# Zero-filling two DRAM buffers: twenty pieces in the weight queue against two whole transfers on ScalarE's queue

## The chip, the cores and the metric

The kernel runs on one core of a Trainium2 chip. The metric is the device time of one execution in microseconds; the table below gives the median of three runs. The engines are TensorE (PE), VectorE (DVE), ScalarE (ACT), GpSimd (POOL) and SyncE (SP). SP, ACT and POOL each have a queue from which they issue DMAs; all DMAs run on the same 16 DMA engines.

## The reference

One inference step of a two-layer decoder with 256 prompt tokens and 8 x 4 sample tokens (288 rows of 1024, float32). Each layer is a mixing sublayer (a gated spatial mixer, a pooling mixer and cross-attention into a memory) and a channel sublayer. Layer 0 has a dense SwiGLU, layer 1 routes each token to 2 of 8 experts:

```python
def swiglu(x, wg, wu, wd):
    return (jax.nn.silu(x @ wg) * (x @ wu)) @ wd

def moe_swiglu(x, w_router, wg, wu, wd):
    xf = x.reshape(-1, D_MODEL)
    logits = xf.astype(jnp.float32) @ w_router.astype(jnp.float32)
    vals, idx = lax.top_k(logits, TOP_K)
    wts = jax.nn.softmax(vals, axis=-1)
    gates = jnp.sum(jax.nn.one_hot(idx, N_EXPERTS, dtype=jnp.float32) * wts[..., None], axis=1)
    out = jnp.zeros(xf.shape, jnp.float32)
    for e in range(N_EXPERTS):
        out = out + gates[:, e:e + 1] * swiglu(xf, wg[e], wu[e], wd[e]).astype(jnp.float32)
```

## The kernel before, in words

**The weight stream.** All large weights lie in DRAM as one stream of chunks of 128 rows x 2048 float32 (1 MB), in the order of use. SP loads chunk c into `raw`, a ring of 6 slots (`load_chunk`, L286). ScalarE copies it to `whi` (rounded to fp32r, `split_hi`, L293), and VectorE takes the difference `wlo` (`split_lo`, L297); these two rings have 3 slots. TensorE makes each product of three matmuls, hi x hi, hi x lo and lo x hi (`mm3`, L309 to L311), and raises `chunk_used`. Load c waits until `lo_ready` says that chunk c - 6 has been split. Chunks 0 to 17 are those of the memory keys and values and of layer 0's mixer. Chunks 18 to 39 (`C_UP` = 18, `UP_CH` = 22) are the dense gate and up weights, one chunk for each of 22 blocks f of the hidden width; then come 12 chunks for the dense down product, 14 for layer 1's mixer and 336 for the experts.

**The dense up stage.** For block f TensorE (`up`, called with f, and `first_up` for f = 0 within the transposes of `turn`) computes gate and up of block f from chunk 18 + f. It waits for `lo_ready` of the chunk and for `H_out` at least f + 1, where `H_out` starts at 2: block f needs the hidden values of block f - 2 done. ScalarE, per block: the split of chunk 20 + f, then the silu of block f (`sg`, L636) once chunk 18 + f is used. VectorE, per block: the `wlo` of chunk 20 + f, then three operations that make `HT_hi`, `hf` and `HT_lo` (L957 to L960). Ahead of this loop both have turned the normalised rows, ScalarE in `turn_hi` (`hT_hi`, L526) and VectorE in `turn_lo` (`hT_lo`, L801). Each engine's instructions run in their written order.

**The two DRAM buffers.** `x_slots` holds 8 x 384 rows of 1024 float32, the normalised token rows sorted by expert; `y_slots` holds 7 x 128 rows of expert results and a last block of 128 rows that stands for "no result". The experts' stage reads slots to which no token was sent, so `x_slots` is filled with zeros, and so is the last block of `y_slots`; the other rows of `y_slots` are written whole by `save_y` ahead of the gather. The zeros come from `zero`, an SBUF tile of 128 x 256 float32 that GpSimd sets first, read again and again; each piece of a fill is 1 KB. Before, `fill` (L275) issues these on SP, 160 rows behind each of the loads of chunks 18 to 35, then 192 rows and the 128 of `y_slots`. Each fill raises `zero_filled` by 16. GpSimd waits for all of them before it scatters the rows of `xm` into `x_slots` (L479). ScalarE's own DMAs are `rows_e` from `x_slots` (L728) and `y_slots` from `y_rows` (L707), once for each of seven experts; SP's queue is q1 in the profile, ScalarE's q10, GpSimd's q0.

Of the kernel before, what the change touches and what calls it, by code (L numbers as in the profile page):

```python
# [27 lines left out]
D, SEQ, DEPTH, NREQ, REQT = 1024, 256, 2, 8, 4  # L28
# [4 lines left out]
FF, NE, FFE = 2816, 8, 3584  # L33
EPS = 1e-6
P = 128
# [7 lines left out]
RAWS, SPL = 6, 3  # L43
# [3 lines left out]
UP_CH = NF  # L47
# [13 lines left out]
FAR = 8192.0  # L61
SLOTS = MAX_ROUNDS * P
Y_ROWS = (NE - 1) * P
FILL = NE * SLOTS // (UP_CH - UP_CH % RAWS) // 32 * 32
FILL_LEFT = NE * SLOTS - FILL * (UP_CH - UP_CH % RAWS)
SETTLES = 7
NEVER = -3.0e38
NORMS = 8
# [26 lines left out]
def build(nc, io):  # L95
# [3 lines left out]
    with ctx:  # L99
# [19 lines left out]
        zero = sb("zero", [P, 256])  # L119
        x_slots = nc.dram_tensor("x_slots", [NE * SLOTS, D], F, kind="Internal").ap()  # L120
        y_slots = nc.dram_tensor("y_slots", [Y_ROWS + P, D], F, kind="Internal").ap()
# [116 lines left out]
        for width in (W_POOL, W_SP, W_SPS, G_V, S_POOL):  # L238
# [27 lines left out]
        zero_filled, x_spread, rows_in, y_saved, got_in = (  # L266
            sem(n) for n in ("zero_filled", "x_spread", "rows_in", "y_saved", "got_in"))
# [1 line left out]

        block = ctx.enter_context(nc.Block())  # L270

        def fill(eng, rows, n):

            blank = zero.rearrange("p (a d) -> p a d", a=1)
            eng.dma_start(rows.rearrange("r (b d) -> (r b) d", b=4).rearrange("(p a) d -> p a d", p=P),  # L275
                          blank.to_broadcast([P, n // 32, D // 4])).then_inc(zero_filled, 16)


        FILLS = UP_CH // RAWS * RAWS + 2

        def load_chunk(sp, c, slot):

            c, row = c
            if not (isinstance(c, int) and c < RAWS):
                sp.wait_ge(lo_ready, c - RAWS + 1)
            sp.dma_start(raw[:, slot, :], io["stream"][bass.ds(row * P, P), :]).then_inc(raw_full[slot], 16)  # L286

        def split_hi(act, c, lap, slot):

            act.wait_ge(raw_full[slot], 16 * lap + 16)  # L290
            if not (isinstance(c, int) and c < SPL):
                act.wait_ge(chunk_used, c - SPL + 1)
            nc.scalar.activation(whi[:, slot % SPL, :], raw[:, slot, :], ACT.Copy).then_inc(hi_ready, 1)  # L293
# [6 lines left out]
        def hi_static(act, *cs):  # L300
            for c in cs:
                split_hi(act, c, c // RAWS, c % RAWS)
# [36 lines left out]
        @block.sync  # L339
        def _(sp):  # L340
            sp.dma_start(const[:, 0:N_FIRST], io["const"][:, 0:N_FIRST]).then_inc(first_in, 16)
            for t in range(2):
                sp.dma_start(mem[:, t, :], io["mem"][t * P:(t + 1) * P, :]).then_inc(mem_in[t], 16)
            for c in (0, 1):
                load_chunk(sp, (c, c), c)
            sp.dma_start(x[:, 0:2, :], io["x_prompt"].rearrange("(t p) d -> p t d", p=P)).then_inc(x_in, 16)
            sp.dma_start(x[0:NS, 2, :], io["x_sample"]).then_inc(x_in, 16)
            for c in range(2, RAWS):
                load_chunk(sp, (c, c), c % RAWS)
            sp.dma_start(const[:, N_FIRST:], io["const"][:, N_FIRST:]).then_inc(const_in, 16)  # L350
            sp.dma_start(table[:, :], io["table"][0]).then_inc(table_in, 16)
            sp.dma_start(state[:, :], io["state"][0]).then_inc(state_in, 16)
            for c in range(RAWS, C_UP):
                load_chunk(sp, (c, c), c % RAWS)
            sp.wait_ge(S["zero_set"], 1)
            with nc.sync.Fori(0, UP_CH // RAWS) as i:
                for j in range(RAWS):
                    c = C_UP + RAWS * i + j
                    load_chunk(sp, (c, c), (C_UP + j) % RAWS)
                    fill(sp, x_slots[bass.ds((RAWS * i + j) * FILL, FILL), :], FILL)  # L360
            for c in range(C_UP + UP_CH // RAWS * RAWS, C_DOWN):
                load_chunk(sp, (c, c), c % RAWS)
            fill(sp, x_slots[NE * SLOTS - FILL_LEFT:NE * SLOTS, :], FILL_LEFT)
            fill(sp, y_slots[Y_ROWS:Y_ROWS + P, :], P)
            with nc.sync.Fori(0, DOWN_CH // RAWS) as i:
                for j in range(RAWS):
                    c = C_DOWN + RAWS * i + j
                    load_chunk(sp, (c, c), (C_DOWN + j) % RAWS)
            for c in range(C_MIX1, C_MIX1 + 2):
                load_chunk(sp, (c, c), c % RAWS)  # L370
            sp.wait_ge(S["x_dense"], KD + 2)
            sp.dma_start(table[:, :], io["table"][1]).then_inc(table_in, 16)
            sp.dma_start(state[:, :], io["state"][1]).then_inc(state_in, 16)
            for c in range(C_MIX1 + 2, C_MOE):
                load_chunk(sp, (c, c), c % RAWS)
            sp.wait_ge(S["dT_done"], 4 * DEPTH)
            sp.dma_start(g_rows, io["g_moe"]).then_inc(gain_in, 16)
            for c in range(C_MOE, C_MOE + RAWS):
                load_chunk(sp, (c, c), c % RAWS)
            sp.wait_ge(S["rounds_ok"], 1)  # L380
            n_rounds = nc.sync.value_load(rounds[0:1, 0:1], min_val=1, max_val=MAX_ROUNDS)
            with nc.sync.Fori(0, n_rounds) as r:
                done = nc.sync.snap(1 >> r)
                with nc.sync.Fori(done, ROUND_CH // RAWS) as i:
                    for j in range(RAWS):
                        row = C_MOE + RAWS * i + j
                        load_chunk(sp, (row + ROUND_CH * r, row), (C_MOE + j) % RAWS)
            sp.dma_start(g_rows, io["g_final"]).then_inc(gain_in, 16)
            for t in range(3):
                out = io["y_prompt"][t * P:(t + 1) * P, :] if t < 2 else io["y_sample"]  # L390
                sp.wait_ge(S["fin_out"], t + 1)
                sp.dma_start(out, xm[0:ROWS[t], t, :]).then_inc(final_stored, 16)
            sp.wait_ge(final_stored, 16 * 3)
            sp.wait_ge(stored, 16 * (MEM_STORES + DEPTH * LAYER_STORES))
# [3 lines left out]
        def _(pool):  # L398
# [70 lines left out]
            link(nc.gpsimd.tensor_scalar(xm[:, 1, :], x[:, 1, :], rstd[:, N_FFN, 1:2], None, ALU.mult))  # L469
            nc.gpsimd.tensor_tensor(xm[:, 1, :], xm[:, 1, :], g_rows, ALU.mult).then_inc(S["xm_tile1_out"], 1)  # L470

            pool.wait_ge(zero_filled, 16 * FILLS)
            pool.wait_ge(S["xm_out"], 2)
            pool.wait_ge(S["xm_tile1_out"], 1)
            pool.wait_ge(S["to_row_out"], 1)
            for j in range(2):
                for t in range(3):
                    r = ROWS[t]
# [27 lines left out]
        def _(act):  # L506
# [50 lines left out]
            for l in range(DEPTH):  # L557
# [68 lines left out]
                turn_hi(l, G_FFN, NT)  # L626

                if l == 0:
                    act.sem_inc(y_saved, 16)
                    with nc.scalar.Fori(0, NF // RAWS) as i:  # L630
                        for j in range(RAWS):
                            c = C_UP + 2 + RAWS * i + j
                            at = C_UP + 2 + j
                            split_hi(act, c, i + at // RAWS, at % RAWS)
                            act.wait_ge(chunk_used, C_UP + RAWS * i + j + 1)
                            nc.scalar.activation(sg[:, j % 2, :], bank[2 + 2 * (j % 2)][:, 0:NT], ACT.Silu)\  # L636
                                .then_inc(S["silu_out"], 1)
                    for f in range(NF // RAWS * RAWS, NF):
                        hi_static(act, C_UP + 2 + f)
                        act.wait_ge(chunk_used, C_UP + f + 1)  # L640
                        nc.scalar.activation(sg[:, f % 2, :], bank[2 + 2 * (f % 2)][:, 0:NT], ACT.Silu)\
                            .then_inc(S["silu_out"], 1)
                    act.sem_inc(S["yT_out"], 2)
                    for i in range(DOWN_CH // RAWS):
                        for what in (2, 3, "y0", 4, "y1", 5, 6, "y2", 7, "y3"):
                            if isinstance(what, int):
                                hi_static(act, C_DOWN + RAWS * i + what)
                                continue
                            j = int(what[1])
                            if 4 * i + j == KD - 1:  # L650
                                act.wait_ge(S["x_dense"], KD)
                                sum_squares(x[:, :, 0:D - 2 * P], N_MIX, signal=False)
                            if j % 2:
                                act.wait_ge(chunk_used, C_DOWN + RAWS * i + 3 * (j + 1) // 2)
                            else:
                                act.wait_ge(S["yT_done"], 2 * i + j // 2 + 1)
                            nc.scalar.activation(yT[:, j % 2, :], bank[6 + j % 2][:, 0:NT], ACT.Copy)\
                                .then_inc(S["yT_out"], 1)


            for t in range(3):
                r = ROWS[t]
# [1231 lines left out]
```

## Time and profile before

| | |
|---|---|
| median of 3 runs | 1576.85 us (1572.63 to 1579.97) |
| the profiled execution | 1572.63 us, span 1570.9 us |
| TensorE busy | 1486.8 us, 95% of the span |
| VectorE, ScalarE busy | 1167.1 us (74%), 956.5 us (61%) |
| DMA | 456.83 MB, mean 291 GB/s |
| mean granted clock of TensorE | 0.979 |

The span is the time from the first to the last instruction in the trace; the execution's own time is somewhat longer. Times in rows are microseconds from the start of the span. A busy TensorE is not TensorE at its peak: matmuls are pipelined and overlap in the rows.

### The profile page before, as it was taken

Reading aid. Unit: us, or ns where it says so; the run is one execution under the profiler, and the core shown is the slowest. Engines: PE = TensorE matmul, PEld = TensorE weight load, DVE = VectorE, ACT = ScalarE, POOL = GpSimd, SP = SyncE. Lnnn points to the kernel's source line nnn. Section 1 sums busy time; section 2 is a strip of 40 time slices with the busy share of each in tenths; the row PEclk is TensorE's granted clock in tenths of the full one; section 3 lists DMA queues with packets and bytes.
Section 4 is the critical chain, followed back from the end, with each engine's and each line's share of the span. In section 5 each row is a group of like instructions: output and inputs, shape, how many; then the busy total and the mean of one; then the engine's idle time right before and its main releaser. Section 6 shows DMA issues by size and latency. Waiting matters only on the chain.

```text
span 1570.9 us, 21544 instructions
## 1 busy us (share of the span) xinstructions
PE 1486.8 (95%) x7632; PEld 1240.1 (79%) x7632; DVE 1167.1 (74%) x1058; ACT 956.5 (61%) x925; POOL 79.4 (5%) x105
## 2 busy tenths in 40 slices
PE   4899899999799869999999999999999999999996
PEld 3687699999687547888888888888888887888774
DVE  3636465554455358888888889888889889889997
ACT  4444354333354237777777777777777777777774
POOL 2011000000201030000000000000000000000011
PEclk9999899999799979999999999999999999999999
DMA  9335577642442238999999999999999999999992
GB/s 356 141 136 176 174 256 232 210 172 81 188 167 96 81 126 332 366 361 398 364 373 389 375 362 386 383 370 379 363 373 379 379 371 379 365 368 357 403 378 90
DMA packets 77097, 456.83 MB, mean 291 GB/s; under 512 B 7649, under 2 KB 20863, under 8 KB 25455
## 3 DMA queue, kind: packets, MB, share of 16 engines
q1 hardware_dynamic: 73086, 442.64, 75.2%
q10 hardware_dynamic: 2016, 7.34, 1.2%
q0 software_dynamic: 1952, 6.28, 1.0%
q8 instruction: 27, 0.44, 0.1%
q14 instruction: 16, 0.12, 0.0%
HBM read 434.63 MB, written 21.88 MB: 291 GB/s over the span
## 4 chain that ended last, share of the span: by engine, by line
PE 87%; DVE 5%; ACT 3%; issue 2%; POOL 1%; ACTq 0%; DMA 0%; DVEq 0%; POOLq 0%; SPq 0%
PE bank L309 28%; PE bank L311 27%; PE bank L310 27%; ACT whi L293 2%; DVE wlo L297 2%; PE bank L1643 2%; PE bank L1289 1%; ACT junk L517 1%; DVE x L1135 0%; DVE hT_lo L801 0%; ACT hT_hi L526 0%; DVE xn L794 0%; PE bank L1416 0%; PE bank L1621 0%; DVE stage L910 0%
## 5 line engine op out<-in xcount | busy, mean ns | idle before, releaser
L297 DVE TENSOR_TENSOR wlo<-raw,whi 128x2048 fp32r<-128x2048 f32 x402 | 920.7, 2292 | 204.9 <-ACT whi L293 192.9
L293 ACT ACTIVATE whi<-raw 128x2048 fp32r<-128x2048 f32 x402 | 768.8, 1915 | 164.7 <-PE bank L311 163.7
L309 PE MATMUL bank<-whi,gT_hi 128*128 128x512 f32 x896 | 364.4, 407 | 2.6 <-DVE gT_lo L1140 2.6
L310 PE MATMUL bank<-wlo,gT_hi 128*128 128x512 f32 x896 | 354.0, 395 | 0.0
L311 PE MATMUL bank<-whi,gT_lo 128*128 128x512 f32 x896 | 353.4, 394 | 0.0
L311 PEld LDWEIGHTS bank<-whi,gT_lo 128*128 128x128 f32 x896 | 169.2, 189 | 39.7
L309 PEld LDWEIGHTS bank<-whi,gT_hi 128*128 128x128 f32 x896 | 169.1, 189 | 36.6 <-issue 2.8
L310 PEld LDWEIGHTS bank<-wlo,gT_hi 128*128 128x128 f32 x896 | 169.7, 189 | 34.2
L309 PE MATMUL bank<-whi,eT_hi 128*128 128x512 f32 x448 | 174.7, 390 | 1.9 <-DVE eT_lo L1155 1.9
L311 PE MATMUL bank<-whi,eT_lo 128*128 128x512 f32 x448 | 175.3, 391 | 0.0
L310 PE MATMUL bank<-wlo,eT_hi 128*128 128x512 f32 x448 | 174.6, 390 | 0.0
L309 PE MATMUL bank<-whi,hT_hi 128*128 128x512 f32 (+4 forms) x304 | 112.4, 370 | 12.3 <-DVE hT_lo L801 7.4
L309 PE MATMUL bank<-hT_hi,whi 128*128 128x288 f32 x384 | 117.8, 307 | 1.8 <-DVE hT_lo L801 1.8
L697 ACT ACTIVATE eT_hi<-bank 128x256 fp32r<-128x256 f32 x112 | 43.1, 385 | 123.7 <-PE bank L1643 123.7
L311 PE MATMUL bank<-hT_hi,wlo 128*128 128x288 f32 x384 | 115.3, 300 | 0.0
L310 PE MATMUL bank<-hT_lo,whi 128*128 128x288 f32 x384 | 115.3, 300 | 0.0
L311 PE MATMUL bank<-whi,hT_lo 128*128 128x512 f32 (+4 forms) x304 | 108.7, 358 | 0.0
L310 PE MATMUL bank<-wlo,hT_hi 128*128 128x512 f32 (+4 forms) x304 | 108.6, 357 | 0.0
L309 PEld LDWEIGHTS bank<-whi,eT_hi 128*128 128x128 f32 x448 | 84.1, 188 | 20.9 <-issue 1.5
L310 PEld LDWEIGHTS bank<-wlo,eT_hi 128*128 128x128 f32 x448 | 84.1, 188 | 17.9
L311 PEld LDWEIGHTS bank<-whi,eT_lo 128*128 128x128 f32 x448 | 84.1, 188 | 17.7
L526 ACT ACTIVATE hT_hi<-bank,const 128x288 fp32r<-128x288 f32 (+1 forms) x64 | 31.4, 494 | 89.9 <-PE bank L1289 89.3
(218 smaller groups left out, 1465.5 us busy)
## 6 DMA issues: line engine op xcount, KB each, us to landing
raw<-in_stream SPq DMA_DIRECT2D x402, 1024.0 KB, 7.0
x_slots<-zero SPq DMA_DIRECT2D x18, 640.0 KB, 9.9
rows_e<-x_slots ACTq DMA_DIRECT2D x7, 512.0 KB, 7.6
y_slots<-y_rows ACTq DMA_DIRECT2D x7, 512.0 KB, 8.7
table<-in_table SPq DMA_DIRECT2D x2, 896.0 KB, 14.3
const<-in_const SPq DMA_DIRECT2D x1, 1192.0 KB, 21.7
stage<-in_mem SPq DMA_DIRECT2D x2, 512.0 KB, 3.9
x<-in_x_prompt SPq DMA_DIRECT2D x1, 1024.0 KB, 11.0
```

Source lines behind the costliest of these rows:

```text
L293: nc.scalar.activation(whi[:, slot % SPL, :], raw[:, slot, :], ACT.Copy).then_inc(hi_ready, 1)
L297: nc.vector.tensor_tensor(wlo[:, slot % SPL, :], raw[:, slot, :], whi[:, slot % SPL, :].bitcast(F), ALU.subtract).then_inc(lo_ready, 1)
L309: nc.tensor.matmul(out, a_hi, b_hi, start=start, stop=False, **kw)
L310: nc.tensor.matmul(out, a_hi, b_lo, start=False, stop=False, **kw)
L311: return nc.tensor.matmul(out, a_lo, b_hi, start=False, stop=stop, **kw)
L517: last = nc.scalar.activation(junk[0:r, 0:src.shape[-1]], src[0:r, t, :], ACT.Square, accum_out=ss[0:r, n, t:t + 1])
L526: nc.scalar.activation(hT_hi[:, k, 0:n_tok], bank[k % 2][:, 0:n_tok], ACT.Copy, scale=gains[:, l, which, k:k + 1]).then_inc(turned_hi, 1)
L697: nc.scalar.activation(eT_hi[:, s % 2, :, :].rearrange("p a b -> p (a b)"), bank[4 + s % 2][:, 0:256], ACT.Copy).then_inc(S["eT_hi_out"], 1)
L1289: last = T.transpose(bank[k % 2][:, t * P:t * P + r], xn[0:r, t, k * P:(k + 1) * P], ident[0:r, 0:r])
L1643: last = T.transpose(bank[4 + s % 2][:, b * P:(b + 1) * P], eh[:, s % 2, b * P:(b + 1) * P], ident)
```

## The change

The helper `fill` and its twenty calls on SP go, and SP's wait for `zero_set` with them. In ScalarE's program, behind `turn_hi` of layer 0's channel sublayer and ahead of its first split in the up stage, stand a wait for `zero_set` and two DMAs: all 3072 rows of `x_slots`, and all 1024 rows of `y_slots` (before, its last 128). GpSimd waits for 32 of `zero_filled`, two transfers.

```diff
-FILL = NE * SLOTS // (UP_CH - UP_CH % RAWS) // 32 * 32
-FILL_LEFT = NE * SLOTS - FILL * (UP_CH - UP_CH % RAWS)
...
-        def fill(eng, rows, n):
-
-            blank = zero.rearrange("p (a d) -> p a d", a=1)
-            eng.dma_start(rows.rearrange("r (b d) -> (r b) d", b=4).rearrange("(p a) d -> p a d", p=P),
-                          blank.to_broadcast([P, n // 32, D // 4])).then_inc(zero_filled, 16)
-
-
-        FILLS = UP_CH // RAWS * RAWS + 2
...
-            sp.wait_ge(S["zero_set"], 1)
             with nc.sync.Fori(0, UP_CH // RAWS) as i:
                 for j in range(RAWS):
                     c = C_UP + RAWS * i + j
                     load_chunk(sp, (c, c), (C_UP + j) % RAWS)
-                    fill(sp, x_slots[bass.ds((RAWS * i + j) * FILL, FILL), :], FILL)
             for c in range(C_UP + UP_CH // RAWS * RAWS, C_DOWN):
                 load_chunk(sp, (c, c), c % RAWS)
-            fill(sp, x_slots[NE * SLOTS - FILL_LEFT:NE * SLOTS, :], FILL_LEFT)
-            fill(sp, y_slots[Y_ROWS:Y_ROWS + P, :], P)
...
-            pool.wait_ge(zero_filled, 16 * FILLS)
+            pool.wait_ge(zero_filled, 32)
...
                 turn_hi(l, G_FFN, NT)
 
                 if l == 0:
+                    act.wait_ge(S["zero_set"], 1)
+                    blank = zero.rearrange("p (a d) -> p a d", a=1)
+                    nc.scalar.dma_start(x_slots.rearrange("(p a) (b d) -> p (a b) d", p=P, b=4),
+                                        blank.to_broadcast([P, NE * SLOTS // P * 4, D // 4])).then_inc(zero_filled, 16)
+                    nc.scalar.dma_start(y_slots.rearrange("(p a) (b d) -> p (a b) d", p=P, b=4),
+                                        blank.to_broadcast([P, 4 * NE, D // 4])).then_inc(zero_filled, 16)
                     act.sem_inc(y_saved, 16)
```

## Rows read from the trace of the kernel before

**Rows 1.** The page, part 1: busy time, share of the span, instructions.
```profile
PE 1486.8 (95%) x7632; PEld 1240.1 (79%) x7632; DVE 1167.1 (74%) x1058; ACT 956.5 (61%) x925; POOL 79.4 (5%) x105
```

**Rows 2.** Windows: length, busy time of PE, PEld, DVE, ACT, POOL; PE clock, DMA share, GB/s.
```profile
215.00:260.00 45.00, 45.00 (x341) 45.00 (x340) 25.29 (x29) 18.18 (x16) 0.00 (x0) 1.00 0.92 276
203.00:370.00 167.00, 166.60 (x1253) 165.79 (x1252) 91.01 (x99) 64.48 (x57) 0.00 (x0) 1.00 0.67 221
590.00:1500.00 910.00, 906.40 (x4064) 737.41 (x4062) 813.59 (x580) 675.00 (x549) 5.78 (x4) 1.00 0.97 372
```

**Rows 3.** Waits of PE from 195 to 370 us: total, times, longest.
```profile
PE bank L309 <- ACTq L643: 0.2, 1, 0.2
```

**Rows 4.** Timeline of ACT: start, duration, line, operation [idle before, releaser].
```profile
196.32 1.28 ACT L293 ACT_TABLE_LOAD   x1
197.62 1.92 ACT L293 ACTIVATE whi<-raw 128x2048 fp32r<-128x2048 f32 x1
...
204.39 0.41 ACT L636 ACTIVATE sg<-bank 128x288 f32<-128x288 f32 x1 [1.33 <-PE bank L311]
...
242.63 0.41 ACT L636 ACTIVATE sg<-bank 128x288 f32<-128x288 f32 x1 [4.16 <-PE bank L311]
```

**Rows 5.** Timeline of DVE from 199 to 203 us.
```profile
199.57 2.29 DVE L297 TENSOR_TENSOR wlo<-raw,whi 128x2048 fp32r<-128x2048 f32 x1 [2.71 <-ACT whi L293]
...
202.71 0.46 DVE L960 TENSOR_TENSOR HT_lo<-hf,HT_hi 128x288 f32 x1
```

**Rows 6.** Timeline of SP's queue from 165 us: start and duration of each issue.
```profile
174.78 0.34 SPq L286 DMA_DIRECT2D raw<-in_stream  x1
...
202.04 0.34 SPq L286 DMA_DIRECT2D raw<-in_stream  x1
```

**Rows 7.** Instructions on x_slots: ns min/median/max, first and last start.
```profile
L275 SPq DMA_DIRECT2D x_slots<-zero x19: 561/561/706, 124.5 to 279.5; - x19
...
L728 ACTq DMA_DIRECT2D rows_e<-x_slots x7: 356/361/3521, 605.8 to 1327.9; - x7
L479 POOL DMA_INDIRECT x_slots<-xm,to_row x6: 858/1518/2434, 573.0 to 583.0; - x6
```

**Rows 8.** Waits of PE from 600 to 615 us.
```profile
PE bank L309 <- DVE eT_lo L1155: 0.9, 1, 0.9
```

**Rows 9.** Issues of the tile state: ns min/median/max, start.
```profile
L352 SPq DMA_DIRECT2D state<-in_state x1: 1794/1794/1794, 7.7 to 7.7; - x1
L373 SPq DMA_DIRECT2D state<-in_state x1: 444/444/444, 407.6 to 407.6; - x1
```

**Rows 10.** Window of the last two fills; the last number is GB/s.
```profile
285.50:287.00 1.50, 1.50 (x13) 1.50 (x13) 0.00 (x0) 0.00 (x0) 0.00 (x0) 1.00 1.09 387
```

**Rows 11.** DMA queues from 585 to 589 us: packets, MB, share of 16 engines.
```profile
q1 hardware_dynamic: 152, 1.11, 66.1%
q0 software_dynamic: 154, 0.57, 34.5%
```

**Rows 12.** Timeline of ACT's queue near 1088 us.
```profile
1087.98 0.36 ACTq L728 DMA_DIRECT2D rows_e<-x_slots  x1
```

**Rows 13.** Timeline of SP's queue near 1089 us.
```profile
1089.11 0.33 SPq L286 DMA_DIRECT2D raw<-in_stream  x1
```

**Rows 14.** DMA queues from 1087.98 to 1090 us.
```profile
q1 hardware_dynamic: 118, 0.85, 100.2%
```

**Rows 15.** DMA queues from 1090.7 to 1091.4 us.
```profile
q10 hardware_dynamic: 65, 0.27, 94.2%
q1 hardware_dynamic: 10, 0.02, 6.2%
```

**Rows 16.** Windows around the start of the transposes of the up stage.
```profile
178.50:182.60 4.10, 0.07 (x1) 0.01 (x1) 2.83 (x4) 0.72 (x2) 1.59 (x4) 0.78 0.81 258
186.00:191.00 5.00, 5.00 (x20) 4.18 (x20) 1.04 (x2) 1.00 (x2) 0.00 (x0) 0.50 0.00 0
191.00:196.00 5.00, 5.00 (x34) 4.17 (x33) 1.55 (x3) 1.70 (x4) 0.00 (x0) 1.00 0.00 0
```

## The prediction

> **What bounds the kernel now.** I read the page first, then the stretch around the edit, then the DMA queues. The page shows TensorE busy for 95% of the span [rows 1]. For the dense up stage I asked the windows: from 203 to 370 us TensorE is busy 166.60 of 167 us at full clock, while the DMA engines are busy for 0.67 of the time [rows 2]. The waits of TensorE from 195 to 370 us are three, 0.2 us each, none for a DMA; the first stands for them [rows 3]. So the stage is TensorE's, the fills that are there now hide behind it completely, and taking them out of SP's queue gives nothing back. What the change can do is delay TensorE.
>
> Three margins decide that. First, ScalarE: it ends the last hT_hi at 196.3, loads a table, splits chunk 20 (whi, 197.62), loads the next table and makes the first silu [rows 4]; VectorE's chain behind it ends with HT_lo at 202.71 + 0.46 = 203.17 [rows 5]. TensorE needs both for the third pair of up blocks (f = 2), which it starts when the block before ends; the silu that is released by that end starts at 204.39 [rows 4]. ScalarE's margin is therefore 204.3 - 203.2 = 1.1 us. Second, the weights: SP issues load 25 at 174.78 and load 26 only at 202.04, because load c waits for the lo part of chunk c - 6 [rows 6]. So when the fill starts, chunks 18 to 25 are on chip. TensorE starts chunk 26 when the silu of chunk 25 is released: 242.6 [rows 4]. From load 26's issue there are 40 us until TensorE wants it. Third, the end of the fills: the first reader is the scatter of GpSimd, whose first instruction (L479) starts at 573.0 [rows 7].
>
> **What is removed.** Nineteen fills of x_slots and one of y_slots leave SP's queue. They cost SP 0.56 to 0.71 us each [rows 7] in a queue that mostly waits for lo_ready, and no one waits for their landing: 0 us. That TensorE never waits for a load excludes a larger gain from this part.
>
> **What is added on ScalarE's queue.** Two issues between turn_hi and the first split. Every instruction of ScalarE after them is queued behind: the table load, the split of chunk 20, the silu; and VectorE and TensorE wait for these. An issue like these takes 0.56 to 0.71 us on SP. But the first DMA that ScalarE issues in this program, at 605.80, took 3.52 us; the others of that line took 0.36 [rows 7]. I take that as the cost of the first use of this queue, which moves to the new first DMA. So 3.52 + 0.64 (the middle of SP's two values) = 4.2 us; bounds 1.2 (two issues of SP's kind) and 7.0 (both as long as a first use). Minus the margin: TensorE is 3.1 us late at f = 2, next to nothing at the lower bound. In return the stall at 605.80 goes: TensorE waited 0.9 us there [rows 8], **-0.9**.
>
> Does ScalarE have to wait until the descriptors of 12.6 MB are made? The issue time says no as far as the trace goes: 1 MB loads in 128 pieces of 8 KB take 0.34 [rows 6], 640 KB in 640 pieces of 1 KB 0.56 [rows 7]: five times the pieces, 0.22 us more. One issue did wait: the first one of state, last of the fourteen that SP issues in the first 8 us, took 1.79 us where the second took 0.44 [rows 9]. The change puts only two transfers on the queue, but each far longer. I take no wait, and keep the other as a rival.
>
> **Where the bytes go.** This is the term that decides. x_slots is 3072 rows of 4 KB, 12.58 MB; y_slots is now filled whole, 1024 rows, 4.19 MB where it was 0.52. Together 16.8 MB, 16384 pieces of 1 KB. With nothing but fills running (285.5 to 287) the engines moved 387 GB/s [rows 10]: 43.4 us. The lower bound of the rate is the mean of 215 to 260 with loads between, 276 GB/s [rows 2]: 61 us.
>
> Do the weight loads slip in between? The queues q1 (SP) and q10 (ScalarE) answer it. From 585 to 589 GpSimd's q0 and SP's q1 both had work, and the engines took 154 packets of one and 152 of the other: in turn [rows 11]. ScalarE's q10 does not share like this. Its transfer was issued at 1087.98 [rows 12], SP's next load at 1089.11 [rows 13]. Until 1090 q1 alone ran, with 100.2%, finishing a load issued before [rows 14]; then from 1090.7 to 1091.4 q10 had 94.2% and q1 6.2% [rows 15]. So transfers of SP and ScalarE are served in the order of their issue. Then load 26, issued at about 206, stands behind the whole 16.8 MB.
>
> The sum for that: x_slots is issued at 196.3, done at 199.8, its packets start at about 200.2; 200.2 + 43.4 = 243.6. Load 26 follows: 1.05 MB at the 372 GB/s of the expert stage [rows 2] is 2.8, and I estimate 0.5 for its completion: 246.9. Split and lo take from 197.62 to 201.86 now [rows 4, 5], 4.2: TensorE can start at 251.1 instead of 242.6, **+8.5 us** (the 3.1 us above lie inside it). Its idle gap is 251.1 - (242.6 + 3.1) = 5.4 us. In the trace a gap of about 4.1 us (178.5 to 182.6) was followed by a clock of 0.50 (1.2 GHz) up to 191 and 1.00 (2.4 GHz) after that [rows 16]: 8.4 us of work at half rate, 4.2 us lost. I add **+4.2** (bounds 0 and 4.2). Loads 27 and later arrive each 2.8 us, against the 6.37 TensorE takes for a chunk ((242.63 - 204.39) / 6, [rows 4]), so the loss happens once. With -0.9: +11.8 us. The profiled execution took 1572.63 (1570.9 of span and 1.7 around it), the lowest of three with a median of 1576.85; 1572.6 + 11.8 = 1584.4, and against the median 1576.85 + 11.8 = **1588.6 us**.
>
> The Trainium skill ("DMA: Bandwidth & Descriptors", section "Queues, rings and completion order") says that each engine goes round-robin between its queue rows, a packet of some 9 to 17 descriptors at a time. By that rule load 26 would be served in turns with the fill and arrive in time, and the result would be the first rival below. The rows of q0 and q1 agree with it; those of q1 and q10 don't show it, though 8 rows of a transfer per engine could also be one such turn.
>
> **Rivals.**
> *The queues take turns, and the fill hides.* A load then needs at most half of the engines' time for itself: twice 2.8 us is 5.6, under the 6.37 a chunk lasts. What stays is ScalarE's 3.1 - 0.9 = +2.2: 1579. For it: q0 and q1 share in this way. Against it: rows of q10. It decides as soon as load 26 lands before about 238. This is the rival on the other side (not slower).
> *ScalarE is held until the pieces are made.* If its queue goes on only when x_slots is through (12.58 MB at 387 GB/s, 32.5 us from 200.2), the table load moves from 196.3 to 232.7, 36.4 us; minus the margin 1.1, plus 4.2 for the clock, minus 0.9: +38.6. If both are waited for (243.6): +49.5. The middle is +44, 1621. For it: the 1.79 us of state. Against it: issue time does not grow with size in any other row. The Trainium skill ("Perfetto Trace Analysis", section "DMA Instruction — HWDGE (DVE, Sync)") says that the sequencer is busy until all descriptors are made, and its diagram lets a buffer fill first; by that rule this rival would come true, and no row of the trace has a transfer of this size.
> *The order holds and sustained writes are slower.* At 276 GB/s the fill ends 17.4 us later: +29, 1606. No stretch of fills alone lasts longer than 2 us in the trace, so this stays open.
> *Faster.* Only the 0.9 us at 605.80 could be won, if the first use costs nothing at 196: 1576. A gain over 0.5% has no place in the profile.
>
> **How the numbers follow.** Chances: order of issue, fill at 300 to 390 GB/s 0.48; order with a slower fill 0.10; turns 0.22; ScalarE held 0.15; anything faster 0.05. The forecast is the first, 1588.6; its own range (0 to 4.2 for the clock, 3.5 or 0.6 for the first use, 43 to 56 us of fill) is 1582 to 1601. The range of all reaches down to the turns with a spread of the median, 1575, and up to the slow fill, 1608; ScalarE held lies above it. A change of 0.5%, 7.9 us, is about what a measurement of this kernel can tell from none. Slower by more: 0.15 + 0.10 + most of 0.48 (a part stays under +7.9 if the clock keeps up) = 0.65. Within 0.5%: 0.22 + 0.08 = 0.30. Faster: 0.05.
>
> **What would show it.** In the profile after: two issues on ScalarE's queue near 196, the first about 3.5 us, the second 0.6; the issue at 605 then 0.36; q10 alone in the stretch 202 to 243; load 26 landing near 247 and one TensorE wait of 5 to 6 us near 246, released by wlo or whi of a chunk, with the clock at 0.5 behind it. Wrong if q1 packets run among the fill's (turns), if an issue on ScalarE's queue takes tens of microseconds (held), or if the wait is above 10 us (slower writes).

## The result, and the profile after

| | before | after |
|---|---|---|
| median | 1576.93 us (4 runs, 1572.63 to 1579.97) | 1604.58 us (4 runs, 1601.8 to 1605.46) |
| ratio | | 1.0174, 95% interval 1.0147 to 1.0201 |
| the profiled execution | 1572.63 us | 1607.63 us, span 1605.9 us |
| mean granted clock of TensorE | 0.979 | 0.970 |

The change makes the kernel slower by 27.65 us in the medians. The forecast was slower by 11.8 us, 1588.6. The measured time lies inside the range of 1575 to 1608, but the mechanism is not the one forecast.

The page of the kernel after, part 1, against [rows 1]: TensorE has nearly the same work in a longer span.

```profile
PE 1493.6 (93%) x7632; PEld 1245.8 (78%) x7632; DVE 1166.7 (73%) x1058; ACT 956.6 (60%) x925; POOL 81.7 (5%) x105
```

The timeline of ACT around the place of the change (start, duration, line, operation, then the idle time before it; ACTq marks the issue of a DMA); it answers to [rows 4]:

```profile
203.20 0.68 ACTq L617 DMA_DIRECT2D x_slots<-zero  x1
203.92 28.51 ACTq L619 DMA_DIRECT2D y_slots<-zero  x1
232.78 1.28 ACT L283 ACT_TABLE_LOAD   x1 [29.09 <-issue]
234.07 1.91 ACT L283 ACTIVATE whi<-raw 128x2048 fp32r<-128x2048 f32 x1
237.30 0.41 ACT L628 ACTIVATE sg<-bank 128x288 f32<-128x288 f32 x1
```

This is the whole result in two lines. The larger fill was issued in 0.68 us. The issue of the one behind it, a third of its size, lasted 28.51 us, and the table load, the split of chunk 20 and the silu stood behind it for 29.09 us. The waits of PE, as in [rows 3], show what that cost:

```profile
PE bank L299 <- DVE HT_lo L952: 27.9, 1, 27.9
```

The releaser is HT_lo, as the prediction had it for f = 2. 29.09 us of idle ScalarE less the margin of 1.1 us, which the prediction read from [rows 4, 5], is 28.0; 27.9 were measured. The windows of the same stretch (length, busy time of PE, PEld, DVE, ACT, POOL; clock, DMA share, GB/s), as [rows 2, 16]:

```profile
203.50:215.30 11.80, 8.08 (x59) 7.61 (x58) 0.52 (x1) 0.19 (x1) 0.00 (x0) 1.00 0.99 352
215.30:232.00 16.70, 0.00 (x0) 0.00 (x0) 0.00 (x0) 0.00 (x0) 0.00 (x0) 0.51 1.09 387
232.00:243.00 11.00, 3.33 (x14) 3.33 (x15) 6.74 (x8) 8.78 (x7) 0.00 (x0) 0.51 1.10 396
243.00:260.00 17.00, 17.00 (x130) 17.00 (x129) 9.48 (x10) 4.43 (x4) 0.00 (x0) 1.00 0.90 355
```

The clock fell to half (1.2 GHz) within the wait, and came back to full (2.4 GHz) at about 243, when TensorE had worked for 3.3 us: half of 3.33 is 1.7 us lost. The rate of the fill is 387 GB/s, that of [rows 10].

What came back lies at the first issue of rows_e. It took 3521 ns in [rows 7]; after, with the queue used before:

```profile
L720 ACTq DMA_DIRECT2D rows_e<-x_slots x1: 379/379/379, 640.9 to 640.9; - x1
```

TensorE's wait of 0.9 us there [rows 8] is gone. How much came back is read from ScalarE's `esg`, which both kernels make: after, it is 35.03 us later ahead of this issue (633.31 and 598.28) and 33.62 us later behind it (658.92 and 625.30), so 1.4 us. They were lost again beside the last expert. Both kernels wait 2.0 us for `eh` there, and the windows from 6 to 14 us behind the last issue of rows_e, before and then after, hold the same work at another clock:

```profile
1333.88:1341.88 8.00, 6.78 (x30) 5.55 (x31) 7.50 (x10) 5.09 (x5) 0.00 (x0) 1.00 0.91 343
1367.53:1375.53 8.00, 6.78 (x24) 5.45 (x25) 5.97 (x10) 4.15 (x4) 0.00 (x0) 0.79 0.83 325
```

That issue is 33.65 us later after the change (1361.53 and 1327.88), the end of the span 35.0: again 1.4. It goes with the first use of the queue: in all ten kernels here in which ScalarE had issued a DMA ahead of rows_e, the clock fell at this place, to 0.70 to 0.83 in the first 4 of these 8 us, and in the four in which it had not, it stayed at 1.00. Why is not shown.

Sum by the trace: 27.9 + 1.7 - 1.4 + 1.4 = +29.6, beside +27.65 in the medians. Of the difference, 1.5 us came back between VectorE's `sel` (608.66 and 572.09) and `esg` (633.31 and 598.28), where TensorE's wait for gT_lo is 1.9 instead of 2.6 us. That is not the first use of the queue: the same 1.6 us are gained in the experiment with both fills on SP, where ScalarE had not issued anything yet, and not in the one with x_slots alone, where it had. The two profiled executions are 35.0 apart, because the one of before was the fastest of its four, and the one of after was already 7.4 us later at the last split before the change (chunk 19: 177.73 instead of 170.36), where both programs are the same; 35.0 less 7.4 is 27.6.

### The profile page after: what moved, and what is told of

The parts are those of the page before. It is cut to its first block, busy times and chain, and to the rows that moved or that the text cites. A ratio compares the mean times of both kernels' runs of the same rounds, so it can differ in the third digit from the quotient of the medians.

```text
span 1605.9 us, 21488 instructions
## 1 busy us (share of the span) xinstructions
PE 1493.6 (93%) x7632; PEld 1245.8 (78%) x7632; DVE 1166.7 (73%) x1058; ACT 956.6 (60%) x925; POOL 81.7 (5%) x105
## 4 chain that ended last, share of the span: by engine, by line
PE 86%; DVE 5%; ACT 3%; issue 2%; ACTq 2%; POOL 1%; DMA 0%; DVEq 0%; POOLq 0%; SPq 0%
PE bank L299 27%; PE bank L301 27%; PE bank L300 27%; ACT whi L283 2%; ACTq L619 2%; DVE wlo L287 2%; PE bank L1635 2%; PE bank L1281 1%; ACT junk L503 1%; ACT hT_hi L512 0%; DVE x L1127 0%; DVE hT_lo L793 0%; DVE xn L786 0%; PE bank L1408 0%; PE bank L1613 0%
## 5 line engine op out<-in xcount | busy, mean ns | idle before, releaser
L299 PE MATMUL bank<-hT_hi,whi 128*128 128x288 f32 x384 | 119.2, 310 | 29.7 <-DVE HT_lo L952 27.9
L299 PEld LDWEIGHTS bank<-hT_hi,whi 128*128 128x128 f32 x384 | 74.2, 193 | 31.8 <-DVE HT_lo L952 28.2
```

The costliest lines, as they stand in the source:

```text
L299: nc.tensor.matmul(out, a_hi, b_hi, start=start, stop=False, **kw)
```

## Experiments

Theory A, formed from the two lines above: an issue returns when the pieces of the transfer ahead of it on the same queue have all been made into work for the DMA engines; these are made about 100 per engine ahead of those that run, and a piece of 1 KB takes 42.3 ns (1 KB x 16 engines at 387 GB/s). The number can be counted. DMA queue q10 from x_slots' issue to the end of y_slots' issue (packets, MB, share of 16 engines):

```profile
q10 hardware_dynamic: 10527, 10.78, 103.5%
```

10527 / 16 = 658 pieces per engine of the 768 of x_slots had started: 110 were ahead. In the experiments below, rows of ACTq are of the timeline (start and duration of an issue), rows of PE of its waits (total, times, longest).

**Is it the second transfer's size?** y_slots' fill is cut to its last 128 rows; 16 pieces per engine instead of 256.

```diff
-nc.scalar.dma_start(y_slots..., blank.to_broadcast([P, 4 * NE, D // 4]))
+nc.scalar.dma_start(y_slots[Y_ROWS:Y_ROWS + P, :]..., blank.to_broadcast([P, 4, D // 4]))
```

> The second transfer fills only the last 128 rows of y_slots (0.52 MB for 4.19), as before the change. Theory A (an issue returns when all pieces of the transfer ahead of it on the same queue are made, and pieces are made some 110 per engine ahead of those that run): the second issue is held 28.5 us as in the changed kernel, TensorE waits 28 us, time 1604 us. Theory B (the hold comes from the total on the queue, 16.8 MB): 13.1 MB would hold it less, by 3.67 MB at 387 GB/s = 9.5 us, so 19 us, time 1595 us.

Measured: 1602.74 us, ratio 1.0162 (1.0142 to 1.0182). ACT's queue and PE's wait:

```profile
199.49 0.68 ACTq L617 DMA_DIRECT2D x_slots<-zero  x1
200.20 28.51 ACTq L619 DMA_DIRECT2D y_slots<-zero  x1
```
```profile
PE bank L299 <- DVE HT_lo L952: 27.9, 1, 27.9
```

A sixteenth of the second transfer leaves its issue at 28.51 us to the hundredth. Its own size counts for nothing.

**Is it the first one's size?** The two lines change places: 256 pieces per engine first, 768 behind.

> The two transfers in the other order: y_slots (4.19 MB, 256 pieces per engine), then x_slots (12.58 MB). Theory A: the second issue is held (256 - 110) pieces x 42.3 ns + 0.7 = 6.9 us, after it nothing; TensorE waits about 6 us, time 1577 + 6 + 2 for the clock - 1 = 1584 us. Theory B (the total): about 28 us again, time 1604 us. Theory C (what the prediction had, transfers of SP and ScalarE run in the order of their issue): a second wait of TensorE for the load of chunk 26, which would land at about 250 us, some 5 to 8 us more, 1590 us.

Measured: 1586.26 us, ratio 1.0058 (1.0037 to 1.0078). ACT's queue and PE's wait:

```profile
202.69 0.68 ACTq L617 DMA_DIRECT2D y_slots<-zero  x1
203.40 7.62 ACTq L619 DMA_DIRECT2D x_slots<-zero  x1
```
```profile
PE bank L299 <- DVE HT_lo L952: 7.1, 1, 7.1
```

The same bytes and the same two instructions cost 18 us less in the other order. The hold follows the transfer ahead: 165 of its 256 pieces had started when it ended, 91 ahead. No load came late behind the 16.8 MB, either.

**Are the bytes free without the hold?** x_slots stays at its place, alone; y_slots is issued behind the up stage.

```diff
-nc.scalar.dma_start(y_slots...)          # behind x_slots
...
 act.sem_inc(S["yT_out"], 2)
+nc.scalar.dma_start(y_slots...)
```

> x_slots alone is issued where the change puts it; the transfer of y_slots is issued behind the up stage on the same queue. Theory A: both issues take about 0.7 us, TensorE has no wait at the first silu, time 1576 us, within 3 us of the kernel before. Theory C: load 26, issued at 202 us, lands only behind the 12.58 MB, at about 241 us, so TensorE waits 2 to 3 us for chunk 26, time 1580 us. Theory D (the issue of a large transfer stalls ScalarE whatever is behind it): 1604 us.

Measured: 1577.09 us, ratio 1.0003 (0.999 to 1.0016). Both issues are short (0.68 and 0.55 us) and PE has no wait over 0.2 us from 196 to 400. Load 26 was issued at 206.64, with the fill running from 201.2; its first pieces ran at 211.25. The queues from 212 to 214 us:

```profile
q1 hardware_dynamic: 88, 0.72, 86.1%
q10 hardware_dynamic: 88, 0.09, 12.9%
```

Piece for piece: 88 of the load and 88 of the fill. As the load's are 8 KB and the fill's 1 KB, the load got eight ninths of the bytes and landed 9.4 us after its issue. This is the experiment that decides the prediction's main step, and it falls: transfers of SP and ScalarE are not served in order of issue.

**Is it a matter of ScalarE's queue?** Both large fills go behind load 25 on SP.

```diff
 load_chunk(sp, (25, 25), ...)
+sp.dma_start(x_slots...)
+sp.dma_start(y_slots...)
 load_chunk(sp, (26, 26), ...)
```

> Both large transfers on SP's queue, behind the load of chunk 25; nothing on ScalarE's queue there. Theory A: the second issue holds SP's queue for about 28.5 us from 176 to 204 us, and load 26 is issued at about 205 us, 3 us later than before, runs behind the fill that ends at about 220 us and lands at 224 us, ahead of the 242 us at which TensorE wants it: no wait of TensorE, time 1575 to 1578 us. If the loss of the change came from the fill's traffic and not from ScalarE's standing still: 1590 us or more.

Measured: 1577.15 us, ratio 1.0005 (0.9995 to 1.0014). The timeline of SP's queue:

```profile
178.28 0.68 SPq L349 DMA_DIRECT2D x_slots<-zero  x1
179.00 33.79 SPq L351 DMA_DIRECT2D y_slots<-zero  x1
```

The same hold on the other queue (33.79 us; the first pieces had to wait for loads that were still running, until 182.9), and it costs nothing: loads 18 to 25 have been issued, and SP has nothing else to do. Load 26, behind y_slots, came at 212.84 instead of the 205 expected and was held for another 10.80 us, to 223.64 (84 and 83 pieces were ahead at the two ends), and TensorE still didn't wait.

**Pieces or bytes?** The zero tile is twice as wide, so each piece is 2 KB and x_slots is 384 pieces per engine.

```diff
-zero = sb("zero", [P, 256])
+zero = sb("zero", [P, D // 2])
```

> Both fills as in the change, same bytes, but in pieces of 2 KB instead of 1 KB, so 384 pieces per DMA engine for x_slots instead of 768. Theory A (an issue returns when the pieces of the transfer ahead of it on its queue have all been made, about 110 of them ahead of those that run; a 2 KB piece takes about twice 42.3 ns): y_slots' issue takes (384 - 110) x 84.7 ns + 0.7 = 23.9 us, TensorE waits about 23, time about 1600. Rival (what counts is bytes: about 1.8 MB may be outstanding, or the fixed lead is not one of pieces): y_slots' issue stays at 28.5 us, TensorE waits 27.9, time about 1604.

Measured: 1602.17 us, ratio 1.0156 (1.0127 to 1.0184); PE's wait is 23.8 us. ACT's queue:

```profile
199.67 24.39 ACTq L619 DMA_DIRECT2D y_slots<-zero  x1
```

23.9 was expected by pieces, 28.5 by bytes. 87 pieces were ahead, about as many as of 1 KB, with twice the bytes. The lead is counted in pieces. The times of this kernel (2 runs) and of the change overlap; the wait in the profile is what tells them apart.

**Are small transfers exempt?** x_slots in eight transfers of 96 pieces per engine each, then y_slots.

```diff
-nc.scalar.dma_start(x_slots..., blank.to_broadcast([P, NE * SLOTS // P * 4, D // 4]))
+for i in range(8):
+    nc.scalar.dma_start(x_slots[i * SLOTS:(i + 1) * SLOTS, :]..., blank.to_broadcast([P, SLOTS // P * 4, D // 4]))
```

> x_slots filled by eight transfers of 384 rows (96 pieces per engine, each smaller than the lead of some 110 pieces) issued back to back on ScalarE's queue, y_slots whole behind them. Theory A: the lead is one of pieces, not of transfers, so the nine issues together take as long as the two did, about 28 to 29 us plus eight times 0.1 to 0.6; TensorE waits about 28, time 1603 to 1608. Rival (a small transfer is taken at once, only a large one holds its queue): the nine issues take 0.7 us each, 6.2 in all, TensorE waits about 5 to 6 us, time about 1582.

Measured: 1602.92 us, ratio 1.016 (1.0133 to 1.0188). The eight issues (ns min/median/max) and PE's wait:

```profile
L618 ACTq DMA_DIRECT2D x_slots<-zero x8: 678/3828/4015, 198.8 to 220.4; - x8
```
```profile
PE bank L299 <- DVE HT_lo L953: 28.1, 1, 28.1
```

The first two went through in 0.68 and 1.14 us; each one behind them took 3.7 to 4.0 us, about 96 pieces x 42.3 ns = 4.06; the lead grew from 92 to 115 pieces over them. Cutting a fill up does not help if the pieces are issued back to back.

**Does the hold grow with the pieces ahead?** x_slots as 768 rows (192 pieces per engine) and the other 2304; y_slots behind the up stage.

```diff
+for lo, hi in ((0, 768), (768, NE * SLOTS)):
+    nc.scalar.dma_start(x_slots[lo:hi, :]..., ...)
```

> x_slots at the place of the change in two transfers: 768 rows (192 pieces per engine), then the other 2304 (576 pieces); y_slots issued behind the up stage. Theory A: only the transfer ahead counts, so the second issue takes (192 - 110) x 42.3 ns + 0.7 = 4.2 us whatever its own size; TensorE waits 3.5 to 4.5 us once, time 1579 to 1582. Rival (the issue takes as long as its own pieces or all pieces before the queue is free again): the second issue takes (768 - 110) x 42.3 ns = 28 us, time about 1604.

Measured: 1579.31 us, ratio 1.0022 (1.0005 to 1.0039). The second issue took 4.91 us (4.2 expected; 92 pieces were ahead, not 110) and PE waited 4.3. With 192, 256 and 768 pieces ahead of it an issue took 4.9, 7.6 and 28.5 us: from the first to the last (28.5 - 4.9) / (768 - 192) = 41 ns for each piece more.

**Is ScalarE a bad place for any DMA?** Before's twenty small fills, each behind a silu on ScalarE's queue.

```diff
-fill(sp, x_slots[bass.ds((RAWS * i + j) * FILL, FILL), :], FILL)     # behind load c, on SP
+fill(x_slots[bass.ds((RAWS * i + j) * FILL, FILL), :], FILL)         # behind silu f, on ScalarE
```

> The twenty small fills of the kernel before, each 40 pieces per engine or fewer, issued on ScalarE's queue, one behind each silu of the up stage, instead of on SP's. Theory A: each transfer has long been made when the next is issued 6.4 us later, so no issue is held; each takes about 0.56 us on ScalarE, which lies beside TensorE's work, and TensorE doesn't wait. The first issue of rows_e at 606 then no longer takes 3.5 us if what it pays is the queue's first use. Time 1575.5 to 1577.5. Rival (ScalarE's queue has no room for DMA issues between its splits and silus): each of the twenty delays TensorE by 0.2 to 0.6 us, time 1581 to 1588.

Measured: 1575.42 us, ratio 0.9991 (0.9977 to 1.0005). The first two issues:

```profile
204.18 2.43 ACTq L622 DMA_DIRECT2D x_slots<-zero  x1
210.28 0.56 ACTq L622 DMA_DIRECT2D x_slots<-zero  x1
```

None was held, and ScalarE's slack of about 4 us a block hides 0.56. One wait of 1.5 us was not expected: the last two fills (0.56 + 0.68) stand at the end of the stage ahead of the increment of yT_out, for which TensorE waits there (0.2 us in the other kernels).

**The first use of a queue.** The kernel before, with only the 128 rows of y_slots issued on ScalarE at the place of the change.

```diff
-fill(sp, y_slots[Y_ROWS:Y_ROWS + P, :], P)
...
+fill(nc.scalar, y_slots[Y_ROWS:Y_ROWS + P, :], P)     # behind turn_hi
```

> The kernel before, with one of its twenty fills (y_slots' last 128 rows, 16 pieces per DMA engine) issued by ScalarE at the place of the change instead of by SP. It tests the term of the first use alone. If the 3.52 us of the issue at 605.80 are the price of ScalarE's queue being used first while the DMA engines are busy: 0.4 to 0.7 us at 197 (the engines are idle there), hidden in the margin of 1.1 us; the issue at 606 then takes 0.36 to 0.40; time 1575.2 to 1576.7, about 1.4 us below before at best. Rival (3.52 us belong to the place at 606, not to the first use): the issue there still takes 3.5 us, time 1576 to 1578.

Measured: 1575.75 us, ratio 0.9999 (0.9987 to 1.0011). The issue at 199 took 0.68 us, and that of rows_e:

```profile
L729 ACTq DMA_DIRECT2D rows_e<-x_slots x1: 383/383/383, 607.5 to 607.5; - x1
```

So the 3.52 us belong to the first use. What sets their length stays open. The first issue took 0.68 us in the nine kernels with a large or small fill at the place of the change, 2.43 us in the loop of the experiment above, and 3.52 to 3.59 us in the four kernels in which rows_e comes first. Busy DMA engines do not decide it. In the experiment above the only packet from 200 to 207.2 us was one of the queue for instructions, and still it took 2.43 us; in the last experiment below GpSimd's fill kept the engines busy from 195 to 197.3, and it took 0.68:

```profile
q14 instruction: 1, 0.01, 0.4%
```
```profile
q0 software_dynamic: 214, 0.88, 100.7%
```

What the first use frees at rows_e does not show in the time, because the clock takes it back. Beside the kernel before, `esg` is 1.66 us later ahead of that issue (599.94 and 598.28) and 0.24 behind it (625.54 and 625.30), 1.4 us gained; the last issue of rows_e is 0.27 us later, and the end of the span 1.8, 1.5 lost, with the clock at 0.73 and 0.84 in the two 4 us that start 6 us behind that issue, where the kernel before has 1.00.

**A queue whose engine has nothing to do.** Both whole fills on GpSimd, behind its last norm of the first layer.

```diff
 power(event(l, E_FFN2), N_FFN, D, 2, 3, N_FFN2)
+if l == 0:
+    nc.gpsimd.dma_start(x_slots...)
+    nc.gpsimd.dma_start(y_slots...)
```

> The two large fills of the change, whole, issued by GpSimd behind its last norm of the first layer (near 183), where it has nothing to do for over 200 us; SP and ScalarE issue none. Theory A: what costs in the change is who is held and not the bytes, so time is that of before, 1575 to 1579, with no wait of TensorE of over 0.5 us from 195 to 445; SP's loads run in turns with the fill and none comes late. GpSimd's own issues may be short or be held up to 44 us, without harm. Rival (a transfer of 12.6 MB that starts at 183, before TensorE has its stock of weights, delays loads, or SP's issues behind it): a wait of TensorE for a load of some 5 us or more, time 1582 to 1590.

Measured: 1573.34 us, ratio 0.9975 (0.9961 to 0.9988). GpSimd's timeline:

```profile
185.95 4.26 POOL L453 DMA_DIRECT2D x_slots<-zero  x1
241.71 1.66 POOL L455 DMA_DIRECT2D y_slots<-zero  x1 [51.50 <-issue]
```

GpSimd was held as well, for 51.50 us, until x_slots had landed (55.3 us after its issue, at 241.3). This hold has no lead of 100 pieces and was longer than the 44 us allowed for, but nobody waits for GpSimd in this stage, and TensorE has no wait over 0.2 us. The gain of 4 us neither theory expected, so the same kernel ran again:

> The same kernel as the one with both fills on GpSimd, once more, beside fresh runs of the kernel before on the same chip. If its gain of 0.25% is of the kernel: ratio 0.996 to 0.999, time 1571.5 to 1575.5. Rival (the gain was the drift of one chip or one hour): ratio 0.999 to 1.001, about 1576.5.

Measured: 1573.11 us, ratio 0.9969 (0.9954 to 0.9984). It is real. About half of it can be shown. At the start of layer 1 TensorE waits for `xn` 9.7 us in the profiles of before, of after and of the nine experiments with no fill on GpSimd, and 7.8 us in the three with one. VectorE's last `xn` there, first in the kernel before, then with the fills on GpSimd:

```profile
411.55 4.43 DVE L794 TENSOR_SCALAR xn<-x,rstd 32x1024 f32<-32x1024 f32 x1 [0.45 <-POOL rstd L419]
```
```profile
414.62 2.47 DVE L786 TENSOR_SCALAR xn<-x,rstd 32x1024 f32<-32x1024 f32 x1 [0.45 <-POOL rstd L405]
```

Beside it GpSimd clears two tiles, in the kernel before and in this one:

```profile
411.46 2.02 POOL L423 MEMSET qs_hi<- 128x2304 f32 x1
413.42 2.02 POOL L423 MEMSET qs_lo<- 128x2304 f32 x1
```
```profile
414.53 2.02 POOL L409 MEMSET qs_hi<- 128x2304 f32 x1
416.49 2.56 POOL L409 MEMSET qs_lo<- 128x2304 f32 x1
```

Before, `xn` ended 0.54 us after the second clear, at 415.98; here 0.54 us after the first, at 417.09, and the second clear took 0.54 us more. One of the two engines stands while the other works. The Trainium skill ("SBUF — State Buffer", section "SBUF: two separate sides") says that VectorE and GpSimd share a port pair which one instruction holds whole; these rows agree. Why `xn` comes in ahead of the second clear here is not shown, and the other 2 us of the gain stay open. The clock may be part of them: the mean granted clock of the ten runs was 0.979 to 0.984 (median 0.980), that of the kernel before beside them 0.976 to 0.982 (0.977).

**Both lessons in one kernel.** x_slots whole on GpSimd, y_slots whole on ScalarE at the place of the change, alone on its queue and with a semaphore of its own.

> x_slots whole on GpSimd's queue as before, y_slots whole on ScalarE's queue at the place of the change, alone there. Theory A: a transfer that has none ahead of it on its queue isn't held, so y_slots' issue takes 0.7 us, inside ScalarE's margin of 1.1; as ScalarE's queue has then been used, the issue of rows_e near 606 takes 0.4 instead of 3.5 us and TensorE's wait of 0.9 there goes. Time 1571.5 to 1573.5, 1 to 1.5 us below both fills on GpSimd. Rival (two queues that both hold fills share one limit of pieces, so ScalarE is held by GpSimd's transfer): y_slots' issue takes several us to tens of us, time 1580 to 1605.

Measured: 1570.66 us, ratio 0.9963 (0.9952 to 0.9975), the fastest kernel of the study. y_slots' issue took 0.68 us, rows_e's 0.38, no wait of TensorE from 590 to 640. ScalarE isn't held by GpSimd's transfer. The time is just below the 1571.5 to 1573.5 expected. In the profiled execution (1566.87, the second fastest of twelve) the clock came back sooner behind the wait for `xn`: 0.84 from 418 to 426 us, where the kernel before had 0.50 from 417 to 425. The queues from 210 to 212 us:

```profile
q1 hardware_dynamic: 59, 0.48, 57.2%
q0 software_dynamic: 59, 0.24, 30.3%
q10 hardware_dynamic: 59, 0.06, 8.8%
```

Three queues, one piece each in turn. Its interval overlaps with that of both fills on GpSimd, so the further 2 us are likely, not shown.

## Why the prediction was right and wrong

- **The removed fills cost nothing on SP**: right. With no small fill on SP and no hold (x_slots alone at its place), the ratio is 1.0003.
- **ScalarE's two issues cost 3.52 + 0.64 = 4.2 us**: this is the step that failed. They took 0.68 + 28.51 = 29.2 us: "I take no wait" put the wait for the pieces of x_slots at nothing, and it is the whole loss. It rested on issues of 8 to 48 pieces per engine [rows 6, 7], all below the lead of 83 to 115, at which no hold shows; from there it was stretched to 768. Rows that never reach a limit say nothing about it. The one row that pointed the other way, the 1.79 us of state [rows 9], last of fourteen issues back to back, was read and given to the rival.
- **The rival "ScalarE is held"** is what happened. It was given 0.15 and a price of 38.6 to 49.5, against 27.65 measured. The hold was 7.3 us shorter than worked out (29.1 instead of 36.4), since the fill's first piece ran 1.3 us after its issue, at 204.5, and not 3.9, and since the queue goes on some 110 pieces, 4.7 us, before the end of x_slots. The Trainium skill's rule ("Perfetto Trace Analysis", section "DMA Instruction — HWDGE (DVE, Sync)"), by which the sequencer is busy until the descriptors are made, agrees with the sum of the two issues; in these traces the time stands at the issue behind, and x_slots' own issue shows 0.68 us.
- **The first use moves from 605.80 with its 3.52 us**: it moved, with 0.68 us. The term's other side, -0.9, was -1.4 there by the trace, and nothing in the end, as the clock took 1.4 us beside the last expert.
- **The fill runs at 387 GB/s**: right, 387.
- **Transfers are served in order of issue, +8.5 us at chunk 26**: wrong; the term is 0. (The 0.5 us in it for a load's completion come from no row.) The queues take turns piece by piece, and the load of 8 KB pieces wins by it. The misreading is one of time: in [rows 13, 15] the load was issued at 1089.11 and the window ended at 1091.4. Its first pieces ran at 1091.65, 2.5 us after its issue, with q10's transfer still running. The load was not behind the transfer of q10, it had not begun. The next window of the kernel before, 1091.4 to 1093, has both:

```profile
q1 hardware_dynamic: 57, 0.47, 72.6%
q10 hardware_dynamic: 66, 0.20, 31.6%
```

 The Trainium skill's rule of turns, cited in the prediction ("DMA: Bandwidth & Descriptors", "Queues, rings and completion order"), agrees in kind. Its turns of 9 to 17 descriptors do not: 59 pieces of each of three queues in 2 us are under 4 per engine and queue, and the three counts are equal.
- **Clock +4.2 us**: the clock fell as forecast, for a wait five times as long, but cost 1.7, as it was at full rate again when TensorE had worked for 3.3 us; in [rows 16] that took longer.
- **Slower, inside the range**: right, but by luck, as the terms that gave it were not there. The two that made the 11.8 (8.5 and 4.2) measured 0 and 1.7, and the one that was dropped measured 27.9.

## What to carry to other kernels

Put a large DMA last on its queue, or on the queue of an engine that has nothing to do for as long as the transfer lasts; what it costs is the hold of whatever is issued next on that queue, on SP and ScalarE about (pieces per engine - 100) x the time of a piece, and only if someone waits for that engine. The order of two transfers alone was worth 18 us here. Before stretching a price from the rows (an issue time, a share of a window), ask whether the rows reach the size that the change makes, and whether each transfer had begun in the window that is read.

## What the runs showed of the hardware that was not expected

- On the queues of SP and ScalarE an issue ended when 83 to 115 pieces per DMA engine of the transfer ahead of it had not started yet, whether they were of 1 KB or 2 KB; the issue behind a large transfer is held, not its own (0.68 us for 12.6 MB).
- Up to three queues share the DMA engines piece for piece (59, 59, 59), so the queue with the larger pieces gets the bytes.
- A load's first piece ran 3.7 us (242.15 after 238.49) to 4.6 us (211.25 after 206.64) after its issue while a fill of many small pieces was running, and 2.5 us after it beside the rows of one expert (1091.65 after 1089.11).
- The first issue of ScalarE's queue took 0.68, 2.43 or 3.5 us at three places of the program, the 0.68 also with busy DMA engines and the 2.43 with idle ones, and what sets it is open; later ones that nothing held took 0.36 to 0.68.
- In each of the ten kernels in which the 1.4 us at the first rows_e were saved, the clock fell beside the last expert (0.79 instead of 1.00 over 8 us in the kernel after) and took them back; in the four others it did not fall.
- On GpSimd's queue the same fill ran in packets of 4 KB (3.47 MB in 848), and its next instruction stood until the fill had landed.
